# Gate and up tiles of an FFN tile projected side by side instead of one after the other

## The edit

The two parts of an FFN tile are no longer two calls of `tile`, one behind the other. For each channel tile k six matmuls are issued, gate and up in turn, each pair with the same kind of weights and the same moving tile. The wait for weights is now for both tiles, ahead of the pair; so are the waits for the banks. Both releases of weights (`w_used`) come at the pair's last two matmuls. The number and shapes of the matmuls stay.

```diff
--- before.py
+++ after.py
@@ -919,15 +919,25 @@
 
 
                 for f in range(FT):
-                    for part in range(2):
-                        i = GATE + 2 * f + part
-                        pe.wait_ge(w_ready, i + 1)
-                        if f >= FFN_SETS:
-                            pe.wait_ge(prod_done if part else gate_scaled, f - FFN_SETS + 1)
-                        elif f < 2:
-                            pe.wait_ge(res_added, 4 + 2 * f + part + 1)
-                        tile(i, bank[f % FFN_SETS * 2 + part][:, 0:OWN], lambda k: n_hi[:, k, :], lambda k: n_lo[:, k, :], range(KT),
-                             True, True, (lambda k: pe.wait_ge(n_ready, k + 1)) if i == GATE else None).then_inc(w_used, 1)
+                    gate, up = GATE + 2 * f, GATE + 2 * f + 1
+                    pe.wait_ge(w_ready, up + 1)
+                    if f >= FFN_SETS:
+                        pe.wait_ge(prod_done, f - FFN_SETS + 1)
+                    elif f < 2:
+                        pe.wait_ge(res_added, 4 + 2 * f + 2)
+                    gate_bank, up_bank = (bank[f % FFN_SETS * 2 + part][:, 0:OWN] for part in range(2))
+                    for k in range(KT):
+                        if f == 0:
+                            pe.wait_ge(n_ready, k + 1)
+                        at, first, last = slice(k * P, (k + 1) * P), k == 0, k == KT - 1
+                        for w, n in ((w_hi, n_hi), (w_hi, n_lo), (w_lo, n_hi)):
+                            starts, stops = first and n is n_hi and w is w_hi, last and w is w_lo
+                            mm_gate = pe.matmul(gate_bank, w[gate % SPLIT][:, at], n[:, k, :], start=starts, stop=stops)
+                            if stops:
+                                mm_gate.then_inc(w_used, 1)
+                            mm_up = pe.matmul(up_bank, w[up % SPLIT][:, at], n[:, k, :], start=starts, stop=stops)
+                            if stops:
+                                mm_up.then_inc(w_used, 1)
                     if f == 0:
                         pe.wait_ge(sq_chain, 2 * KT - 1)
                         pe.matmul(bank[6][:, 0:OWN], ones[:, :], sq_sum[:, :], start=True, stop=True).then_inc(sums_ready, 1)
```

## What the kernel has to compute

```python
def encoder_layer(x, ...):
    ...
    x = x + jnp.concatenate([ya, yb], axis=-1) @ w_out
    h = rmsnorm(x, norm2_g)
    x = x + (jax.nn.silu(h @ w_gate) * (h @ w_up)) @ w_down   # D_FF = 2816
    return x
```

## The kernel as it stood

| | before |
|---|---|
| time, median of 3 (us) | 438.87 (438.52 to 439.13) |
| span of the profiled execution, slowest core (us) | 436.9 |
| its 8 cores (us) | 434.8 to 436.9 |
| mean granted TensorE clock of the cores | 0.987 to 0.989 |
| PE busy (us, share) | 413.0, 95% |
| DVE busy | 231.9, 53% |
| ACT busy | 175.2, 40% |
| POOL busy | 100.9, 23% |
| chain of waits that ended last | PE 83%, DVE 11%, ACT 3% |
| matmuls of gate and up (n_hi, n_lo) | 3 x 352, 338 ns median each |
| first and last of them start (us) | 142.4, 329.9 |

### Profiler output for the unedited kernel

The page is one execution under the profiler, slowest core; times in us unless marked ns, Lnnn a source line. Parts: engine busy times, 40 slices in busy tenths (PEclk is TensorE's granted clock), DMA queues, the critical chain, the costliest instruction groups (busy, mean ns, idle before and its releaser), DMA issues.

```text
span 436.9 us, 5982 instructions; the slowest of 8 cores (434.8 to 436.9 us)
## 1 busy us (share of the span) xinstructions
PE 413.0 (95%) x2414; PEld 405.0 (93%) x2414; DVE 231.9 (53%) x334; ACT 175.2 (40%) x261; POOL 100.9 (23%) x98
## 2 busy tenths in 40 slices
PE   0799999999999999999999999999999999999991
PEld 0478999999999999999999999999999999999981
DVE  2982699697499576544435444453543333233204
ACT  3665855284363244433343333334332333322210
POOL 3980089200069201110010011001000011111200
PEclk9999999999999999999999999999999999999995
DMA  7999999325144414543343434434343344431005
GB/s 176 324 329 312 314 328 339 128 81 164 44 146 145 147 46 147 149 141 115 126 138 104 144 106 135 125 117 144 88 132 107 123 132 134 132 111 59 1 0 144
DMA packets 22747, 64.19 MB, mean 147 GB/s; under 512 B 2416, under 2 KB 8176, under 8 KB 22592
## 3 DMA queue, kind: packets, MB, share of 16 engines
q1 hardware_dynamic: 22320, 62.69, 45.9%
q0 software_dynamic: 256, 1.11, 0.9%
q10 hardware_dynamic: 144, 0.01, 0.0%
HBM read 62.23 MB, written 1.57 MB: 146 GB/s over the span
## 4 chain that ended last, share of the span: by engine, by line
PE 83%; DVE 11%; ACT 3%; DMA 1%; issue 1%; DVEq 0%; ACTq 0%
PE bank L801 27%; PE bank L802 27%; PE bank L803 27%; DVE xt_lo L618 3%; PE bank L856 3%; ACT junk L484 1%; DVE tab L644 1%; DMA w_raw<-in_w_in 1%; DVE chunk_rstd L625 1%; DVE y_out L795 1%; DVE own_tmp L623 1%; DVE chunk_var L634 1%; DVE w_lo L613 1%; DVE chunk_rstd L629 1%; DVE chunk_rstd L627 1%
## 5 line engine op out<-in xcount | busy, mean ns | idle before, releaser
L613 DVE TENSOR_TENSOR w_lo<-w_raw,w_hi 128x1024 fp32r<-128x1024 f32 (+1 forms) x82 | 102.7, 1254 | 134.0 <-ACT w_hi L474 134.0
L474 ACT ACTIVATE w_hi<-w_raw 128x1024 fp32r<-128x1024 f32 (+1 forms) x82 | 84.8, 1037 | 89.8 <-PE bank L803 89.0
L801 PE MATMUL bank<-n_hi,w_hi 128*128 128x384 f32 x352 | 119.6, 340 | 0.2 <-DVE n_lo L745 0.2
L803 PE MATMUL bank<-n_hi,w_lo 128*128 128x384 f32 x352 | 119.2, 339 | 0.0
L802 PE MATMUL bank<-n_lo,w_hi 128*128 128x384 f32 x352 | 119.2, 339 | 0.0
L801 PEld LDWEIGHTS bank<-n_hi,w_hi 128*128 128x128 f32 x352 | 66.0, 188 | 0.7 <-DVE n_lo L745 0.5
L802 PEld LDWEIGHTS bank<-n_lo,w_hi 128*128 128x128 f32 x352 | 66.0, 188 | 0.1
L803 PEld LDWEIGHTS bank<-n_hi,w_lo 128*128 128x128 f32 x352 | 66.0, 188 | 0.0
L801 PE MATMUL bank<-h_hi,w_hi 128*128 128x384 f32 x176 | 59.6, 339 | 0.0
L802 PE MATMUL bank<-h_lo,w_hi 128*128 128x384 f32 x176 | 59.6, 339 | 0.0
L803 PE MATMUL bank<-h_hi,w_lo 128*128 128x384 f32 x176 | 59.6, 339 | 0.0
(11 more groups left out here) (127 smaller groups left out, 483.5 us busy)
## 6 DMA issues: line engine op xcount, KB each, us to landing
x_raw<-in_x SPq DMA_DIRECT2D x24, 512.0 KB, 13.0
w_raw<-in_w_gate SPq DMA_DIRECT2D x22, 512.0 KB, 3.5
w_raw<-in_w_up SPq DMA_DIRECT2D x22, 512.0 KB, 3.5
w_raw<-in_w_down SPq DMA_DIRECT2D x16, 512.0 KB, 3.4
w_raw<-in_w_out SPq DMA_DIRECT2D x8, 512.0 KB, 4.2
w_raw<-in_w_in SPq DMA_DIRECT2D x6, 512.0 KB, 11.3
w_raw<-in_w_down SPq DMA_DIRECT2D x8, 384.0 KB, 3.1
xt_raw<-in_xt SPq DMA_DIRECT2D x8, 240.0 KB, 8.7
```

Of the source, the lines that this page charges most:

```text
L474: act.activation(w_hi[i % SPLIT][:, 0:n], w_raw[i % RAW][:, 0:n], ACT.Copy).then_inc(w_hi_done, 1)
L613: dve.tensor_tensor(w_lo[i % SPLIT][:, 0:n], w_raw[i % RAW][:, 0:n], w_hi[i % SPLIT][:, 0:n].bitcast(F32), ALU.subtract).then_inc(w_ready, 1)
L801: pe.matmul(into, hi, m_hi, start=first, stop=False)
L803: return pe.matmul(into, lo, m_hi, start=False, stop=last)
```

## A guess before measuring

TensorE was taken to bound the kernel, busy from one projection to the next. New idle time of +2.15 us ahead of pair 2 and -0.5 us for the n_lo wait gave +1.65 on 438.87: 440.5 us, range 439.5 to 441.6.

## On the chip

The kernel now needs 0.60% more time.

| | before | after |
|---|---|---|
| time, median (us) | 438.89 (438.52 to 439.13, 4 runs) | 441.51 (440.57 to 441.91, 4 runs) |
| ratio to before | | 1.0060, 95% interval 1.0048 to 1.0072 |
| span of the profiled execution, slowest core | 436.9 | 440.1 |
| its 8 cores | 434.8 to 436.9 | 436.1 to 440.1 |
| mean granted clock of the cores | 0.987 to 0.989 | 0.984 to 0.988 |

What follows compares the result with a forecast made beforehand.

Steps and rivals of the forecast that it cites:

- the matmuls keep their pace: FFN gate and up matmuls: the 1,056 reordered ones keep their step, 0.1767 us each, 8.48 us per pair.
- the 0.5 us wait for the last n_lo goes: Pair 0: last n_lo channel tile needed about 7.4 us in, not 3.7, so its wait goes, -0.5 us.
- pushes the variance and all behind it back by 1.25 us: VectorE after pair 0: rest of GATE+4 runs ahead of the variance; GATE+5 ends at 162.35, not 161.10.
- pair 2 starts 2.15 us late: Start of pair 2: could start at 160.2 but waits for GATE+5 until 162.35, 2.15 us of new idle time.
- later pairs wait for nothing: Pairs after pair 2: weight rounds done some 5.6 us after the pair before ended, of 8.48, so no wait.
- the sum of the prediction (+1.65): Whole kernel: +2.15 us of idle ahead of pair 2, -0.5 us for the n_lo wait, +1.65 us.
- this is all: Whole kernel: the sum has only two terms, +2.15 and -0.5 us, giving 440.5 us.

Runs made afterwards that it cites:

- the waits alone: Against the changed kernel: joint waits and releases kept, but each pair's 24 gate matmuls issued first, then its 24 up matmuls; 442.91 us, ratio 1.0064 to 1.0100.

## Review

### Why the prediction was right, and the term that it lacked

The measured outcome is 441.51 us against 438.89, 0.60% slower (0.48 to 0.72%). The main cause: pair 2 now waits for both of its weight tiles, and the second of them, GATE+5, is rounded only behind the chain that finds the norm factor. TensorE stands idle for 1.9 us on every core at that point, and on 5 of 8 cores its clock then fell to half for some 3 us, which cost 1.6 us more. With the split of GATE+5 moved ahead of that chain, and everything else as changed, the wait and the lower clock were gone and the kernel took 438.52 us, against 439.21 us of the kernel before on the same chip.

- The prediction said that the matmuls keep their pace when gate and up are issued in turn. They do: with all pairs interleaved and no wait left, the 1,056 matmuls took 187.0 us from the first to the last start, against 187.5 us before, which had one short wait more. Right.
- It said that the 0.5 us wait for the last n_lo goes. It went, and 187.5 - 187.0 = 0.5 us is its worth. The matmuls themselves had stood idle for only 0.2 us of it; the rest was in the steps around that gap. Right.
- It said that GATE+4, now released at the end of pair 0, pushes the variance and all behind it back by 1.25 us, and that pair 2 starts 2.15 us late. The shift was 1.0 us, since TensorE had ended pair 0 slightly earlier than assumed and the split began at 151.00 and not 151.2. The late start was 2.1 us. The mechanism is right, and its size within 0.1 us, though partly by two errors that cancel: the weights were ready at 162.08 and not 162.35, and pair 2 could have started at 160.04 and not 160.2. The 2.1 us add up from the 0.65 us that the joint wait costs when GATE+4 is still released early, 1.0 us by which the late release pushed the rest of GATE+5 back, and 0.5 us by which TensorE now reaches pair 2 earlier.
- It said that later pairs wait for nothing. None did. Right. On the three cores that kept the full clock the stretch is 1.7 us longer than before, which is the sum of the prediction (+1.65).
- It said that this is all. That is the step that failed: the sum lacked a term for what the idle time does to TensorE's clock. On 5 of 8 cores the granted clock fell to 0.50 (1.2 GHz of 2.4) 0.8 to 1.5 us after the restart, each matmul step took 0.32 us and not 0.177 for about 3.2 us, and the stretch grew by 1.6 us more, to 190.8 us. The kernel ends with its slowest core, so its time can be expected between +1.7 and +3.3 us: +2.6 us measured, where 1.65 us was forecast. The middle of the range was 1.0 us too low. That the time still fell inside it, by 0.1 us, is luck: nothing in the range stood for the clock, and one of the four executions, with 441.91 us, lies above it.

That the idling is what lowers the clock was tested: with three idle-filling matmuls in the same 2.1 us, and the weights as late as with the change, no core's clock fell, and the stretch took 189.2 to 189.3 us on all eight. Each such count is from one profiled execution of a kernel. The Trainium skill, "TensorE: Matmul & The Clock Gate", section "What's actually happening", says that the clock has two levels, 1.2 and 2.4 GHz, and that activity is what releases the lower one. The traces agree, with granted clocks of 0.50 and 1.00. Why three cores escaped after the same wait is not shown; counted from each core's own first instruction, they began pair 2 at 159.61, 160.41 and 161.83, the five others between 159.88 and 162.13, so the time of the restart does not tell them apart. And in whole-kernel time the filled wait (441.23 us) and the open one (441.51 us) can't be told apart; the 1.6 us are shown core by core only.

That the joint waits and releases, and not the order of issue, make the loss was tested from the other side too: with the old order and only the joint waits and releases, the kernel took 442.91 us. With pair 0 alone done the old way, so that GATE+4 is released early, the wait shrank to 0.5 us, no clock fell, and the kernel took 440.14 us.

### What to carry to other kernels

Joining two tiles into one unit of work makes the first release as late as the second and the second need as early as the first; look for the one place where the helpers' fixed order puts a long chain between the two, here the norm factor, because the steady state may have slack enough (no wait in the 19 later pairs here) while that one place has none. Price a new idle time of TensorE at more than its length: here 1.9 us of idling cost 1.6 us more on 5 of 8 cores, while 0.5 us cost nothing beyond itself and a late first step. Where a kernel's time is that of its slowest of 8 cores, compare the same stretch core by core; it repeated within 0.1 us where the whole time moved by 1 us.

### What the runs showed of the hardware

- A wait of 1.9 to 2.1 us in a stream of matmuls was followed by a granted clock of 0.50 on 5 of 8 cores (the change) and on 7 of 8 (the waits alone). With the change the fall came 0.8 to 1.5 us after work had begun again (core 2: restart at 162.13, first long matmul at 162.94) and lasted some 3.2 us. With the waits alone it came 0.5 to 1.5 us after the restart on five cores, and on two the first matmul behind the wait was already slow (0.69 us).
- A wait of 0.5 us at the same place was followed by no fall on any of 8 cores. None followed either when three further matmuls filled the 2.1 us.
- Adding into another bank with every matmul neither shortened nor lengthened the step: 12 steps of interleaved matmuls took 2.12 us on core 2 after (199.98 to 202.10), as 12 steps of the output projection did before, where each third matmul goes to another bank.
